# First norm of a hybrid diffusion layer: sums, root and reciprocal with tokens on partitions, and values of the second rows ahead of the first keys

**Profile.** How to read it: one execution, slowest core, us unless ns; L and a number is a source line. 1 busy time by engine, 2 the same in 40 slices (tenths; PEclk the granted TensorE clock), 3 DMA queues, 4 the chain that set the end, 5 groups by cost and what they waited for, 6 DMA issues and landing times.

```text
span 249.7 us, 5170 instructions; the slowest of 8 cores (247.1 to 249.7 us)
## 1 busy us (share of the span) xinstructions
PE 231.6 (93%) x2126; PEld 133.5 (53%) x2126; DVE 142.9 (57%) x427; ACT 62.5 (25%) x135; POOL 3.7 (1%) x18
## 2 busy tenths in 40 slices
PE   8965989999999999979749999999999999999993
PEld 7712646667899889955334333232223226555552
DVE  1527769780859997964890200183855276953444
ACT  2185232335412502021122201204202205020003
POOL 2010100000000000000000000000000000000000
PEclk9999999999999999999988888888888888888887
DMA  6999999999999999999999999999999999999801
GB/s 155 322 324 328 340 348 345 335 334 338 346 345 341 333 337 346 323 336 333 350 332 352 332 350 341 337 350 332 337 332 324 341 343 344 333 340 346 256 15 63
DMA packets 11943, 79.05 MB, mean 317 GB/s; under 512 B 1408, under 2 KB 1920, under 8 KB 2832
## 3 DMA queue, kind: packets, MB, share of 16 engines
q1 hardware_dynamic: 11920, 78.72, 93.6%
HBM read 78.19 MB, written 0.53 MB: 315 GB/s over the span
## 4 chain that ended last, share of the span: by engine, by line
PE 71%; DMA 21%; SPq 3%; DVE 2%; issue 1%; ACT 0%; DVEq 0%
PE BANK L1435 28%; PE BANK L1469 14%; DMA WT<-ada 10%; DMA WT<-win 10%; PE BANK L1135 6%; PE BANK L1182 6%; PE BANK L1178 4%; PE BANK L1267 4%; PE BANK L1410 2%; DVE WT L750 2%; SPq L434 2%; PE BANK L1223 1%; PE BANK L1374 1%; PE BANK L1280 1%; PE BANK L1250 1%
## 5 line engine op out<-in xcount | busy, mean ns | idle before, releaser
L1435 PE MATMUL BANK<-WT,H 128*32 128x512 f32 (+1 forms) x576 | 72.2, 651 | 0.0
L750 DVE SCALAR_TENSOR_TENSOR WT<-WT,COND_ALL 128x1024 f32<-128x1024 f32 x40 | 47.3, 1221 | 21.4 <-DMA WT<-ada 20.0
L1435 PEld LDWEIGHTS BANK<-WT,H 128*32 128x32 f32 x576 | 19.9, 122 | 43.9 <-issue 42.6
L1469 PE MATMUL BANK<-WT,ACTF 128*32 128x256 f32 x528 | 35.1, 437 | 0.0
L1469 PEld LDWEIGHTS BANK<-WT,ACTF 128*32 128x32 f32 x528 | 19.1, 124 | 15.1
L1135 PE MATMUL BANK<-H,WT 128*128 128x128 f32 x192 | 22.4, 276 | 0.0
L1135 PEld LDWEIGHTS BANK<-H,WT 128*128 128x128 f32 x192 | 21.8, 192 | 0.5 <-issue 0.2
L1074 DVE SCALAR_TENSOR_TENSOR CV<-UT,SM,CV 128x86 f32<-128x86 f32 x88 | 21.2, 304 | 0.8
L638 ACT ACTIVATE US<-BANK,R2C 128x512 f32<-128x512 f32 (+1 forms) x9 | 5.9, 652 | 54.9 <-PE BANK L1435 53.8
L1066 DVE TENSOR_TENSOR BASE<-UT,TAPS 128x4 f32<-128x4 f32 x11 | 1.8, 163 | 29.9 <-ACT UT L655 29.2
L1178 PE MATMUL BANK<-WT,H 128*128 128x272 f32 x64 | 15.7, 395 | 2.9 <-ACT H L524 2.8
(11 more groups left out here) (205 smaller groups left out, 220.1 us busy)
## 6 DMA issues: line engine op xcount, KB each, us to landing
WT<-ada SPq DMA_DIRECT2D x24, 1024.0 KB, 23.0
WT<-up SPq DMA_DIRECT2D x22, 1024.0 KB, 22.0
WT<-down SPq DMA_DIRECT2D x10, 1024.0 KB, 20.9
WT<-win SPq DMA_DIRECT2D x9, 1024.0 KB, 26.0
WT<-wout SPq DMA_DIRECT2D x4, 1024.0 KB, 28.7
XS<-xs SPq DMA_DIRECT2D x4, 512.0 KB, 7.8
TB<-table SPq DMA_DIRECT2D x1, 1095.0 KB, 29.2
WT<-wvg SPq DMA_DIRECT2D x1, 1088.0 KB, 17.4
```

Of the source, the lines that this page charges most:

```text
L750: last = dve.scalar_tensor_tensor(out=x, in0=x, scalar=1.0, in1=COND_ALL[:, :], op0=ALU.mult, op1=ALU.mult, accum_out=SUMS[:, n:n + 1])
L1435: last = pe.matmul(t[o:o + STRIP, 0:n], H2[:, k, STRIP * i:STRIP * i + STRIP], w[:, 512 * (k % 4) + a:512 * (k % 4) + a + n], start=k == 0 ...
L1469: last = pe.matmul(t[STRIP * c:STRIP * c + STRIP, 0:Q4], ACTF[:, k, group(g)], w[:, o:o + Q4], start=k == 0, stop=k == FT - 1, skip_group_ ...
```

**Starting point.**

- Time, median of 3 runs: 255.68 us (252.85 to 258.59)
- Profiled execution, its own time: 251.62 us
- Its span on the slowest core, core 1: 249.7 us (all cores 247.1 to 249.7)
- TensorE, matmuls busy: 231.6 us (93%)
- VectorE busy: 142.9 us (57%)
- ScalarE busy: 62.5 us (25%)
- Main DMA queue: 78.72 MB, 93.6% of 16 engines' span
- Mean granted TensorE clock, core 1: 0.908

**Computes.**

```python
def rms_norm(x, g):
    y = x * lax.rsqrt(jnp.mean(x * x, axis=-1, keepdims=True) + EPS)
    return y * g

def trunk_layer(x, cond, ...):                       # x (1, T, 1024), w_in (1024, 2576)
    mod = (jax.nn.silu(cond) @ ada_w + ada_b)         # ada_w (1024, 6 * 1024)
    sh1, sc1, gt1, sh2, sc2, gt2 = split(mod, 6)
    h = rms_norm(x, norm_g[0]) * (1 + sc1) + sh1
    z = h @ w_in                                      # q, k, v, o, gates g, gu, gv, pz, cb, cc, cx
    y, st = mixers(z)                                 # mLSTM, gated MLP, pooling, short convolution
    x = x + gt1 * rms_norm(y @ w_out, norm_g[1])
    h = rms_norm(x, norm_g[2]) * (1 + sc2) + sh2
    a = dwconv_centred(h @ ffn_up, ffn_conv)          # ffn_up (1024, 5632)
    val, gate = split(a, 2)
    return x + gt2 * rms_norm((silu(gate) * val) @ ffn_down, norm_g[3]), st
```

**Change tried.** The square sums of the four strips are copied out by ScalarE as before. Four products of one column each then use 128 tokens of them as the stationary side, so that the sums of 512 tokens lie in a 128 x 4 tile with the tokens on partitions (`sst`). Root and reciprocal are taken on that tile. Four products of a broadcast column with the identity spread the reciprocals back over all partitions (`ssb`), and VectorE reads them from PSUM in `normalised`. The two first modulation products stand between these steps, and a one-element root on ScalarE stands ahead of them. On TensorE the values of rows 2 and 3 come before the keys of rows 0 and 1. The constant `STRIP_SUM` is gone.

```diff
@@ -121,7 +121,7 @@
 
 
 OUTPUTS = [(("pos", k), 2 + k, 1) for k in range(4)]
-OUTPUTS += [("cb0", 0, 1), ("cb1", 1, 1), ("ss", 0, 1), ("ssb", 1, 1), row((2, 0), 2), row((0, 0), 3), col((2, 0), 7), col((0, 0), 2),
+OUTPUTS += [("cb0", 0, 1), ("cb1", 1, 1), ("ss", 0, 1), row((2, 0), 2), ("sst", 0, 1), row((0, 0), 3), ("ssb", 1, 0), col((2, 0), 7), col((0, 0), 2),
            row((2, 1), 2), row((0, 1), 7), col((2, 1), 2), col((0, 1), 7),
            ("vg0", 4, 2), ("vg1", 5, 2), ("vg2", 6, 2), ("vg3", 0, 2), ("k0", 1, 1), ("k1", 3, 1), ("gi", 2, 1), ("gf", 4, 1),
            ("q", 5, 1), ("pz", 6, 1), ("cc", 0, 1), ("cx", 1, 1), ("pl", 7, 1), ("cols", 4, 2),
@@ -189,7 +189,6 @@
-        STRIP_SUM = sb("STRIP_SUM", [P, P])
@@ -216,6 +215,7 @@
+        RC = sb("RC", [P, 2, TT])
@@ -323,7 +323,7 @@
-        xn_ready, mod_ready, h_ready = sem("xn_ready"), sem("mod_ready"), sem("h_ready")
+        rc_ready, xn_ready, mod_ready, h_ready = sem("rc_ready"), sem("xn_ready"), sem("mod_ready"), sem("h_ready")
@@ -514,10 +514,13 @@
                 t = wait_out(act, name)
                 act.activation(ADA[:, i, :], t[:, 0:HALF], ACT.Copy).then_inc(drained_by(name), 1)
 
+            act.activation(SPARE[:, 1:2], EPSC[:, :], ACT.Sqrt)
             t = wait_out(act, "ss")
             act.activation(RT[:, 0:T], t[:, :], ACT.Copy).then_inc(drained_by("ss"), 1)
-            t = wait_out(act, "ssb")
-            act.activation(RT[:, 0:T], t[:, :], ACT.Sqrt, bias=EPSC[:, :], scale=1.0 / D).then_inc(drained_by("ssb"), 1)
+            copy_row(0)
+            t = wait_out(act, "sst")
+            act.activation(RC[:, 0, :], t[:, 0:TT], ACT.Sqrt, bias=EPSC[:, :], scale=1.0 / D).then_inc(drained_by("sst"), 1)
+            copy_row(1)
 
 
             def modulate(k, a, b, ready):
@@ -525,9 +528,9 @@
                     .then_inc(ready, 1)
 
             for i in range(4):
-                if i < 2:
-                    copy_row(2 * i)
-                    copy_row(2 * i + 1)
+                if i == 1:
+                    copy_row(2)
+                    copy_row(3)
 
                 act.wait_ge(amod_ready, i + 1)
                 for a, b in [(0, T)] if i else [(0, T // 2), (T // 2, T)]:
@@ -701,7 +704,6 @@
 
 
             dve.wait_ge(small_loaded, 16)
-            dve.tensor_copy(STRIP_SUM[:, :], small("strips").to_broadcast([P, P])).then_inc(strip_sum, 1)
             dve.tensor_copy(REVERSED[:, :], IDENT[:, ::-1]).then_inc(strip_sum, 1)
             link(dve.tensor_reduce(STRIP_ID[:, :], IDENT.rearrange("p (c t) -> p t c", c=STRIPS), mybir.AxisListType.X, ALU.add))
             dve.tensor_copy(ACROSS[:, :].rearrange("p (c t) -> p c t", c=STRIPS), STRIP_ID[:, :].unsqueeze(1).to_broadcast([P, STRIPS, STRIP]))\
@@ -773,11 +775,14 @@
             def over(cols, width):
                 return cols.unsqueeze(2).to_broadcast([P, cols.shape[1], width])
 
-            wait_copied(dve, "ssb")
+            wait_copied(dve, "sst")
+            dve.reciprocal(RC[:, 1, :], RC[:, 0, :]).then_inc(rc_ready, 1)
+
             def normalised(i, a, b):
 
                 k = slice(2 * i, 2 * i + 2)
-                return dve.tensor_tensor(H[:, k, a:b], XS[:, k, a:b], RS[:, a:b].unsqueeze(1).to_broadcast([P, 2, b - a]), ALU.mult)
+                t = wait_out(dve, "ssb")
+                return dve.tensor_tensor(H[:, k, a:b], XS[:, k, a:b], t[:, a:b].unsqueeze(1).to_broadcast([P, 2, b - a]), ALU.mult)
 
             def first_cols(i):
 
@@ -791,10 +796,8 @@
                 scale_cols(0, 2 * i, 2).then_inc(amod_ready, 1)
 
 
-            link(dve.reciprocal(RS[:, 0:T // 2], RT[:, 0:T // 2]))
             normalised(0, 0, T // 2).then_inc(xn_ready, 1)
             first_cols(0)
-            link(dve.reciprocal(RS[:, T // 2:T], RT[:, T // 2:T]))
             normalised(0, T // 2, T).then_inc(xn_ready, 1)
             for i in range(1, 4):
                 normalised(i, 0, T).then_inc(xn_ready, 1)
@@ -1162,13 +1165,18 @@
                     last = pe.matmul(t[o:o + STRIP, :], ONES[:, 0:STRIP], H[:, k, :], start=n < 2, stop=n >= 2,
                                      skip_group_check=True)
             done(last)
+            modulation(FIRST_ROWS[0])
             wait_copied(pe, "ss")
-            pe.wait_ge(strip_sum, 1)
+            t = free_bank("sst")
+            for g in range(TT):
+                last = pe.matmul(t[:, g:g + 1], RT[:, cols(g)], small("strips"), start=True, stop=True)
+            done(last)
+            modulation(FIRST_ROWS[1])
+            pe.wait_ge(rc_ready, 1)
             t = free_bank("ssb")
-            done(pe.matmul(t[:, :], STRIP_SUM[:, :], RT[:, 0:T], start=True, stop=True))
-
-            for c in FIRST_ROWS[:2]:
-                modulation(c)
+            for g in range(TT):
+                last = pe.matmul(t[:, cols(g)], RC[:, 1, g:g + 1].to_broadcast([P, P]), IDENT, start=True, stop=True)
+            done(last)
             for c in FIRST_ROWS[:2]:
                 modulation_cols(c)
 
@@ -1182,8 +1190,22 @@
                 return pe.matmul(out_bank(f"k{j}")[:, :], w[:, DG * k + P * j:DG * k + P * j + P], H[:, k, 0:T], start=k == 0,
                                  stop=k == KC - 1)
 
-            for name in ("vg0", "vg1", "vg2", "vg3", "k0", "k1"):
+            for name in ("vg0", "vg1", "vg2", "vg3"):
                 free_bank(name)
+
+            def keys_of(i):
+
+                if i == 0:
+
+                    pe.wait_ge(xn_ready, 5)
+                    free_bank("k0")
+                    free_bank("k1")
+                for j in range(2):
+                    for k in (2 * i, 2 * i + 1):
+                        last = keys(j, k)
+                    if i == 3:
+                        done(last)
+
             for i in range(4):
                 for g in range(TT):
                     if i == 0:
@@ -1200,14 +1222,13 @@
                         modulation(c)
                     for c in FIRST_ROWS[2:]:
                         modulation_cols(c)
-                for j in range(2):
-                    for k in (2 * i, 2 * i + 1):
-                        last = keys(j, k)
-                    if i == 3:
-                        done(last)
+                if i == 1:
+                    keys_of(0)
+                if i:
+                    keys_of(i)
 
             pe.wait_ge(gates_ready, 2 * TT)
-            pe.wait_ge(strip_sum, 3)
+            pe.wait_ge(strip_sum, 2)
             for kind, name in enumerate(("gi", "gf")):
                 t = free_bank(name)
                 for g in range(TT):
```

**After the run.** New time over old: 1.0341, so slower.

The changed kernel took 263.23 us, the median of 4 executions (262.0 to 266.67), against 254.48 us for the kernel before (4 executions, 252.85 to 258.59): a ratio of 1.0341 with a 95% interval of 1.0193 to 1.0489. It takes longer, by 1.9 to 4.9%; that the loss is over 2% is likely, but the interval does not settle it. In the two executions that this ratio counts, the clock of cores 0 to 5 was 0.854 to 0.865, as low as in the profiled one.

The account below looks back on a forecast made before the run. Weight transfers, not TensorE, were taken as the bound where the change acts. 2 us gained at the norm was to leave 0 to 1 us behind the keys and about 0.5 us at the end: 255.0 us, within 251.5 to 257.8.

Parts of the forecast that it names:

- no change: Whole kernel: time within 2% of the kernel before, chance 0.88; 255.0 us expected.
- transfers of weights are the limit and TensorE is not: Where the change acts: weight transfers set the pace, DMA engines' share 1.00 at 335 to 336 GB/s.
- the landing at 121.29 us stays: Last modulation weights before the up-projection: they land when they did, so the end keeps hardly any gain, about 0.5 us.
- the first normalised half would come 2 us earlier: First norm: table load (1.28 us) and a wide reciprocal (1.75 us) leave the path, about 1 us is added.
- the second rows' values could hardly move ahead of 33.0 us: Wait for the keys' weights: of 3.7 us of values, at most 1 us moves ahead; input scaled at 32.98 us.
- The way to slower: Values before keys: scaled rows at 34.5 us, TensorE idles 1.5 us longer, transfers run dry; 257.5 us; over 2% slower, 0.05.

**Why the prediction was wrong.**

The prediction was 255.0 us within 251.5 to 257.8, "no change"; the kernel took 263.23 us, 3.4% longer (1.9 to 4.9%).

The main cause: the new order makes TensorE wait 1.57 us for the scaled second rows, ahead of a long stretch of dense products, and behind that wait the granted clock of most neighbouring pairs of cores goes from 1.00 to 0.81, on the slowest core between 44 and 46 us, for some 160 us. At 0.81 the values and keys take 1.22 times as long. Slots of the weight ring come free later, the transfers run dry in places, and TensorE becomes the limit itself: on the slowest core its own work fills the chain of waits from 38 to 229 us. What the 0.81 costs is shown by two cores of one die in the same execution of the changed kernel. Both had the wait, and they began the values of the second rows at 33.40 and 33.17 us. The one that went to 0.81 began the up-projection at 142.47 us and had a span of 256.6 us; the one that stayed at 1.00 began it at 129.94 us and had 250.2 us.

That the wait brings it on is shown by the kernel before with nothing but such a wait of 1.56 us: it took 260.31 us, where the kernel before beside it took 252.41 us. Every one of its five executions had a pair held early, that is, both cores at a mean clock of at most 0.885 and one of them at 253 us or more; the kernel before had 1 such pair of 128. With zeros for the normalised data, and all waits kept, no pair was held, and the median was 254.66 us (253.02 for the kernel before).

The wait is not the whole of it. With the wait filled by constant products the changed kernel still took 257.6 us, the median of 11; five of these executions took 252.3 to 254.44 us, and five others had a held pair. The new norm alone, in the old order, had a held pair in 5 of 10 executions and a median of 255.83 us. And the slowest core of the profiled execution was at 0.67 of the clock from 20 to 28 us already, ahead of the wait, and began the second rows' values about 5 us later than the two cores above; its span was 264.9 us, against 256.4 to 258.4 us on the other cores at 0.81.

- The prediction held that transfers of weights are the limit and TensorE is not. That was right for the kernel before: share 1.00 at 335 to 336 GB/s. The step that failed was taking it as given for the kernel after, "the landing at 121.29 us stays". It stayed, at 121.71 us, on the core of the profiled execution that was at full clock both from 20 to 33 us and from 44 to 100 us. On the cores at 0.81 TensorE took its place as the limit. And a landing stays only while slots come free before the queue has drained: the values' weights are used until all four row pairs are done, and the next load waits for exactly that slot, which came free at 63.3 instead of 54.6 us on the slowest core.
- That the first normalised half would come 2 us earlier was wrong in size: it came 0.16 us earlier (22.02 for 22.18 us). The wide reciprocals went, but the table load now stands ahead of the copy of the sums, which began at 18.10 for 17.76 us, and a modulation product with its copy stands inside the chain from there to the spreading products. With the new norm alone the five executions without a held pair took 251.37 to 253.69 us, for a median of 252.41 us in the kernel before: the norm brought no time.
- That the second rows' values could hardly move ahead of 33.0 us was right: on core 1 they began at 33.38 us, the keys of before at 33.01.
- The way to slower that the prediction named, values that wait for their scaled rows and slots that come free later, had the right sign and links: TensorE idle 1.57 us ahead of the values, where it had stood 0.74 us for the keys' weights on the same core, slots later, transfers dry. Its size was off, 257.5 us for 263.23, and its chance of 0.05 far too small, because it reckoned only with the lateness. Lateness of that size costs next to nothing here: with the wait kept and filled in the kernel before, the two executions of six that had no held pair took 252.27 and 252.45 us. A larger one does cost: two cores without an early 0.81, one in the changed kernel and one with zero data, were at half clock for part or all of the time from 20 to 34 us; their slot came free at 60.45 and 61.68 us, and their spans were 256.2 and 257.1 us. The term that the prediction lacked is the lower clock of the 160 us behind the wait.

The Trainium skill, on the page "TensorE: Matmul & The Clock Gate", Part 1, tells of a peak-current limiter that takes a whole die to 13/16 of the clock under dense products on several of its cores, depending on the data, and for as long as the load lasts. By that rule the kernel before should have been held early in its dense stretch as well, which begins at 33 us, and the change would have altered little. Level and data agree with the traces: 0.81, and none of it in the first stages with zero data. The extent and the duration do not, and the measurement decides: in the changed kernel cores 4 and 5 were at 0.81 from 46 to 100 us while 6 and 7 of the same die were at 1.00; the kernel before ran dense products on all eight cores at 1.00 from 40 to 100 us; and on the changed kernel's slowest core the hold ended near 206 us with TensorE still busy.

What stays open is why the wait brings the 0.81 on. It is a matter of odds for each pair of cores: 1 of 128 early in the kernel before, 6 of 40 with the new norm alone, 6 of 44 with the changed kernel's wait filled, 7 of 16 with the new order alone, 11 of 20 with the wait alone, 13 of 16 with the whole change. The half clock that often follows the wait is not the link: with the new order alone a core that was at 1.00 from 20 to 44 us was held, and with zero data one at 0.57 from 34 to 38 us was not. That the cores of a pair step into the dense stretch together after the gap is a guess that no run here tests. Why the new norm alone raises the odds stays open too.

**What to carry to other kernels.**

A DMA-bound kernel keeps its landing times only as long as slots come free in time and TensorE stays faster than the transfers: for each reordering, follow the chunk whose release the next load waits for, and ask how much later it may come before the queue is dry. Be wary of a wait of TensorE ahead of its densest stretch, put there to gain some overlap: 1.6 us of gap cost some 8 us here (260.31 for 252.41), since the clock behind it fell. Judge such a change by the granted clock and span of every core over many executions, not by one profile, and try a candidate with zero data when a clock is suspected.

**What the runs showed of the hardware.**

In the profiled executions the 0.81 came for two cores at a time, 0 and 1, 2 and 3, 4 and 5, 6 and 7, not for a die. Where it came early, it lasted about 160 us: on core 3 of the changed kernel it came between 44 and 46 us and ended so, with TensorE busy:

```profile
...
core 3: us, PE busy (x) PEld busy (x) DVE busy (x) ACT busy (x) POOL busy (x), PEclk, DMA share, GB/s
...
204.00:206.00 2.00, 2.00 (x17) 0.64 (x12) 1.91 (x9) 0.49 (x2) 0.00 (x0) 0.81 1.03 340
...
208.00:210.00 2.00, 2.00 (x24) 0.64 (x20) 0.00 (x0) 0.00 (x0) 0.00 (x0) 1.00 0.99 356
...
```

In the kernel before with only the wait added it ended between 204 and 208 us too. The same level cost nothing that shows where it came late: with the new norm alone all eight cores ran at 0.81 from 144 to 240 us, and that execution took 252.09 us, as the kernel before did (252.41).
